# Decoder layer on eight cores: the mix product in two column parts, its rows turned by a diagonal and accumulated onto the own rows

### What is the reference?

```python
def rmsnorm(x, g):
    xf = x.astype(jnp.float32)
    y = xf * lax.rsqrt(jnp.mean(xf * xf, axis=-1, keepdims=True) + EPS)
    return (y * g.astype(jnp.float32)).astype(x.dtype)
...
def reference(x, g_mix_pre, w_in, w_pool, pool_scale, rel_bias, g_pool_out, g_attn_out,
              w_out, g_mix_post, g_mlp_pre, w_up, w_down, g_mlp_post):
    b, s, _ = x.shape
    for i in range(DEPTH):
        h = rmsnorm(x, g_mix_pre[i])
        z = h @ w_in[i]
        u, q, k, v = jnp.split(z, [POOL_WIDTH, POOL_WIDTH + ATTN_WIDTH,
                                   POOL_WIDTH + 2 * ATTN_WIDTH], axis=-1)
        y_pool = rmsnorm(pool_mixer(u, w_pool[i], pool_scale[i]), g_pool_out[i])
        y_attn = moba_attention(q.reshape(b, s, N_HEADS, HEAD_DIM),
                                k.reshape(b, s, N_HEADS, HEAD_DIM),
                                v.reshape(b, s, N_HEADS, HEAD_DIM), rel_bias)
        y_attn = rmsnorm(y_attn, g_attn_out[i])
        mix = jnp.concatenate([y_pool, y_attn], axis=-1) @ w_out[i]
        x = x + rmsnorm(mix, g_mix_post[i])
        h = rmsnorm(x, g_mlp_pre[i])
        ff = jnp.square(jax.nn.relu(h @ w_up[i])) @ w_down[i]
        x = x + rmsnorm(ff, g_mlp_post[i])
    return x
```

### What does the change do?

The products with the second half of w_out are made in two parts of 256 columns, each in a bank of its own, so the first part is scaled, added and squared while the second is multiplied; the mean square adds both squares. The own rows are turned into banks 6 and 7 ahead of the mean, and the mix's rows are multiplied by a diagonal of their scale (`diag_mix`) and added there, in place of x1s and its transposes. The last bank of w_down's sum is multiplied by its gain row in two halves, with the mean between them. Fill matmuls go from 8 and 5 to 2. Three blocks of `direct` change places, and some splits of w_up (`up_hi(22)`, the second half of `up_lo(20)`) come later.

```diff
--- before.py
+++ after.py
@@ -113,7 +113,7 @@
         q_tok = mixed[:].rearrange("p g t -> p (g t)")
         u_tok = mix[0:REACH, :]
         y_chan, y_sq = mgg[:, 0:HALF // 2], mgg[:, HALF // 2:]
-        x1s = q_blocks[:, :, :].rearrange("p c n -> p (c n)")
+        diag_mix = reverse[:]
         h2T = bias[:, :, :].rearrange("p b n -> p (b n)")[:, 0:KC * TOK].bitcast(F16).rearrange(
             "p (c a t) -> p c a t", a=2, t=TOK)
         aT = hT[:, 0, :, :].rearrange("p c n -> p (c n)").bitcast(F32).rearrange("p (f t) -> p f t", t=TOK)
@@ -133,7 +133,7 @@
         neg_max, row_sum, row_inv = stat[:, 9:13], stat[:, 13:17], stat[:, 17:21]
         ss_half, mean, r_row = stat[:, 21:27], stat[:, 27:33], stat[:, 33:39]
         shifted = stat[:, 39:43]
-        s_own, s_inv, r_mix_s, r_hidden = stat[:, 43:44], stat[:, 44:45], stat[:, 45:46], stat[:, 46:47]
+        s_own, s_inv, r_hidden = stat[:, 43:44], stat[:, 44:45], stat[:, 46:47]
         gT = stat[:, 48:48 + G_COLUMNS]
         g_ws, g_up_ws = stat[:, 76:76 + KC], stat[:, 84:84 + KC]
 
@@ -167,8 +167,8 @@
         pv_mm, attn_squared, yT_attn = sem("pv_mm"), sem("attn_squared"), sem("yT_attn")
         squared, sum_mm, mean_ready, r_ready = sem("squared"), sem("sum_mm"), sem("mean_ready"), sem("r_ready")
         s_ready, own_scaled = sem("s_ready"), sem("own_scaled")
-        mix_pool_mm, mix_pool_ready, mix_mm, mix_ready, mix_gained, x1s_ready, x1_ready, r_hidden_ready = (
-            sem(n) for n in ("mix_pool_mm", "mix_pool_ready", "mix_mm", "mix_ready", "mix_gained", "x1s_ready",
+        mix_pool_mm, mix_pool_ready, mix_mm, mix_ready, mix_gained, diag_mix_ready, x1_ready, r_hidden_ready = (
+            sem(n) for n in ("mix_pool_mm", "mix_pool_ready", "mix_mm", "mix_ready", "mix_gained", "diag_mix_ready",
                              "x1_ready", "r_hidden_ready"))
         h2T_mm, h2_hi, h2_lo, h2_direct = sem("h2T_mm"), sem("h2_hi"), sem("h2_lo"), sem("h2_direct")
         relu_done, sq_done, aT_mm, a_ready = (
@@ -253,8 +253,8 @@
         def direct(u):
 
             places = {24: (raw_slot(19), raw_free(19)), 25: (slot_f32(V_SLOT), (pv_mm, 1)),
-                      26: (raw_slot(20), raw_free(20)), 27: (slot_f32(OUT_SLOTS[2]), (mix_mm, 1)),
-                      28: (slot_f32(OUT_SLOTS[3]), (mix_mm, 1)), 29: (raw_slot(21), raw_free(21)),
+                      26: (slot_f32(OUT_SLOTS[2]), (mix_mm, 2)), 27: (slot_f32(OUT_SLOTS[3]), (mix_mm, 2)),
+                      28: (raw_slot(20), raw_free(20)), 29: (raw_slot(21), raw_free(21)),
                       30: (raw_slot(22), raw_free(22)), 31: (raw_slot(23), raw_free(23))}
             return places[u] if u in places else (slot_f32(FREED[u - 32]), (unit_used, u - 31))
 
@@ -281,7 +281,7 @@
         def score_bank(p):
             return bank[4 + p]
 
-        q_bank, u_bank, mix_bank = bank[2], bank[3], bank[0]
+        q_bank, u_bank = bank[2], bank[3]
         y_pool_bank = bank[0]
         qT_bank = mix_pool_bank = ff_bank = bank[2]
         mixed_bank = pv_bank = bank[3]
@@ -296,14 +296,18 @@
         def gain_of(column):
             return gT[:, column:column + NPAIR].unsqueeze(2).broadcast_to([P, NPAIR, TOK])
 
+        def mix_part(half):
+
+            return bank[half][:, 0:HALF // 2]
+
         def h2_blocks(pair):
-            return bank[pair][:, 0:2 * P].rearrange("p (b h t) -> p h b t", b=2, h=2)
+            return bank[6 + pair][:, 0:2 * P].rearrange("p (b h t) -> p h b t", b=2, h=2)
 
         def h2_parts(part, pair):
             return h2T[:, :, part, :].rearrange("p (h b) t -> p h b t", h=2)[:, :, 2 * pair:2 * pair + 2, :]
 
         def h2_last(pair):
-            return bank[pair][:, 0:2 * P].rearrange("p (b h t) -> p b h t", b=2, h=2)[:, :, 1, :]
+            return bank[6 + pair][:, 0:2 * P].rearrange("p (b h t) -> p b h t", b=2, h=2)[:, :, 1, :]
 
         def a_blocks(g):
             return bank[g % 2][:].rearrange("p (b h t) -> p h b t", b=4, h=2)
@@ -576,15 +580,17 @@
             nc.scalar.activation(y_sq, pv_bank[:, 0:HALF // 2], ACT.Square, scale=1 / HALF ** 0.5).then_inc(attn_squared, 1)
             up_hi(20, 1, 2)
             up_hi(21, 0, 1)
-            act.wait_ge(mix_ready, 1)
-            square(1, mix[:], junk[:, 0:HALF], 1 / D ** 0.5)
+            for half in range(2):
+                part = slice(half * HALF // 2, (half + 1) * HALF // 2)
+                act.wait_ge(mix_ready, half + 1)
+                square(1 + 3 * half, mix[:, part], junk[:, part], 1 / D ** 0.5)
             up_hi(21, 1, 2)
-            up_hi(22)
             for pair in range(2):
                 act.wait_ge(h2T_mm, pair + 1)
                 nc.scalar.activation(h2_parts(0, pair), h2_blocks(pair), ACT.Copy).then_inc(h2_hi, 1)
+            up_hi(22)
             act.wait_ge(x1_ready, 1)
-            act.wait_ge(squared, 2)
+            act.wait_ge(squared, 3)
             square(2, mix[:], junk[:, 0:HALF], 1 / D ** 0.5)
             up_hi(23)
 
@@ -603,7 +609,7 @@
             for g in range(NGROUP):
                 relu_op(g)
             act.wait_ge(ff_mm, 1)
-            act.wait_ge(squared, 3)
+            act.wait_ge(squared, 4)
             square(3, ff_bank[:], junk[:, 0:HALF], 1 / D ** 0.5)
             act.wait_ge(out_ready, 1)
             act.dma_start(out[:, HALF:], mix[TOK:, :]).then_inc(y_stored, 16)
@@ -750,26 +756,24 @@
             up_lo(19, 1, 2)
             mean_square(M_ATTN, EPS)
             up_lo(20, 0, 1)
-            up_lo(20, 1, 2)
-            dve.wait_ge(mix_mm, 1)
             dve.wait_ge(mix_pool_ready, 1)
             dve.wait_ge(r_ready, M_ATTN + 1)
-            nc.vector.scalar_tensor_tensor(out=mix[:], in0=mix_bank[:], scalar=r_row[:, M_ATTN:M_ATTN + 1], in1=mixp[:],
-                                           op0=ALU.mult, op1=ALU.add).then_inc(mix_ready, 1)
-            dve.wait_ge(mix_ready, 1)
+            for half in range(2):
+                dve.wait_ge(mix_mm, half + 1)
+                part = slice(half * HALF // 2, (half + 1) * HALF // 2)
+                nc.vector.scalar_tensor_tensor(out=mix[:, part], in0=mix_part(half), scalar=r_row[:, M_ATTN:M_ATTN + 1],
+                                               in1=mixp[:, part], op0=ALU.mult, op1=ALU.add).then_inc(mix_ready, 1)
+            dve.wait_ge(mix_ready, 2)
             dve.wait_ge(row_ready, 1)
             nc.vector.tensor_tensor(mgg[:], mix[:], rows[:, R_MIX_POST, :], ALU.mult).then_inc(mix_gained, 1)
             mean_square(M_MIX, EPS)
             dve.wait_ge(r_ready, M_MIX + 1)
-            link(nc.vector.tensor_tensor(r_mix_s, r_row[:, M_MIX:M_MIX + 1], s_own, ALU.mult))
+            nc.vector.tensor_scalar(diag_mix, ident[:], r_row[:, M_MIX:M_MIX + 1], s_own, ALU.mult,
+                                    ALU.mult).then_inc(diag_mix_ready, 1)
             dve.wait_ge(mix_gained, 1)
             dve.wait_ge(own_scaled, 1)
-            for pair in range(2):
-                part = slice(pair * 2 * P, (pair + 1) * 2 * P)
-                nc.vector.scalar_tensor_tensor(out=x1s[:, part], in0=mgg[:, part], scalar=r_mix_s,
-                                               in1=x_own_s[:, part], op0=ALU.mult, op1=ALU.add).then_inc(x1s_ready, 1)
-
-            dve.wait_ge(squared, 2)
+
+            dve.wait_ge(squared, 3)
             nc.vector.scalar_tensor_tensor(out=mix[:], in0=mgg[:], scalar=r_row[:, M_MIX:M_MIX + 1], in1=x_own[:],
                                            op0=ALU.mult, op1=ALU.add).then_inc(x1_ready, 1)
             for pair in range(2):
@@ -777,6 +781,7 @@
                 nc.vector.tensor_tensor(h2_parts(1, pair), h2_blocks(pair), h2_parts(0, pair),
                                         ALU.subtract).then_inc(h2_lo, 1)
             mean_square(M_X1, EPS)
+            up_lo(20, 1, 2)
             up_lo(21)
             up_lo(22)
             dve.wait_ge(r_ready, M_X1 + 1)
@@ -793,10 +798,14 @@
 
             dve.wait_ge(ff_mm, 1)
             dve.wait_ge(row_ready, NROW)
-            dve.wait_ge(squared, 4)
-            nc.vector.tensor_tensor(mgg[:], ff_bank[:], rows[:, R_MLP_POST, :], ALU.mult).then_inc(ff_scaled, 1)
-            mean_square(M_FF, EPS)
-            dve.wait_ge(ff_scaled, 1)
+            dve.wait_ge(squared, 5)
+            for half in range(2):
+                part = slice(half * HALF // 2, (half + 1) * HALF // 2)
+                nc.vector.tensor_tensor(mgg[:, part], ff_bank[:, part], rows[:, R_MLP_POST, part],
+                                        ALU.mult).then_inc(ff_scaled, 1)
+                if half == 0:
+                    mean_square(M_FF, EPS)
+            dve.wait_ge(ff_scaled, 2)
             dve.wait_ge(r_ready, M_FF + 1)
             nc.vector.scalar_tensor_tensor(out=mix[:], in0=mgg[:], scalar=r_row[:, M_FF:M_FF + 1], in1=mix[:],
                                            op0=ALU.mult, op1=ALU.add).then_inc(out_ready, 1)
@@ -820,7 +829,7 @@
             def fill(n):
 
                 for _ in range(n):
```

(62 more changed lines are left out.)

### Where does the old version spend its time?

The page is one execution under the profiler, slowest core; times in us unless marked ns, Lnnn a source line. Parts: engine busy times, 40 slices in busy tenths (PEclk is TensorE's granted clock), DMA queues, the critical chain, the costliest instruction groups (busy, mean ns, idle before and its releaser), DMA issues.

```text
span 163.2 us, 2237 instructions; the slowest of 8 cores (162.0 to 163.2 us)
## 1 busy us (share of the span) xinstructions
PE 147.8 (91%) x885; PEld 68.6 (42%) x885; DVE 74.3 (46%) x100; ACT 72.4 (44%) x96; POOL 17.6 (11%) x44
## 2 busy tenths in 40 slices
PE   6999999999999999999998989999999999766640
PEld 2289344344446444633554655555334333121110
DVE  0027999889042877869456764931202000000021
ACT  3396989855468465494929494050023000000010
POOL 6247000030300010100001204200000000000010
PEclk9999999999999999999999999999999999999996
DMA  3999999999999999999998999999999999999602
GB/s 124 253 303 321 345 342 349 347 301 333 306 297 279 399 328 309 318 349 337 346 331 321 317 289 311 317 327 353 313 359 325 357 353 341 323 355 302 228 0 64
DMA packets 8849, 49.70 MB, mean 305 GB/s; under 512 B 1042, under 2 KB 1699, under 8 KB 3848
## 3 DMA queue, kind: packets, MB, share of 16 engines
q1 hardware_dynamic: 8540, 49.02, 90.7%
q0 software_dynamic: 160, 0.40, 1.2%
q10 hardware_dynamic: 140, 0.15, 0.3%
HBM read 49.29 MB, written 0.27 MB: 304 GB/s over the span
## 4 chain that ended last, share of the span: by engine, by line
PE 49%; issue 36%; DMA 4%; ACT 3%; POOL 2%; DVE 2%; POOLq 0%; SPq 0%; DVEq 0%
PE bank L850 13%; PE bank L883 11%; DMA x_tok<-in_x_dram 4%; PE bank L937 4%; PE bank L866 4%; PE bank L816 2%; PE bank L891 2%; PE bank L860 2%; PE bank L823 2%; PE bank L1020 2%; POOL stat L435 2%; PE bank L827 1%; ACT split L482 1%; PE bank L892 1%; PE bank L921 1%
## 5 line engine op out<-in xcount | busy, mean ns | idle before, releaser
L642 DVE SCALAR_TENSOR_TENSOR split<-raw,stat,split 128x1024 f16<-128x1024 f32 (+1 forms) x12 | 21.6, 1816 | 5.2 <-ACT split L482 5.2
L1058 PE MATMUL bank<-split,hT 128*64 128x512 f32 x88 | 20.1, 597 | 3.9 <-DMA split<-in_w_down_dram 3.9
L850 PE MATMUL bank<-hT,split 128*128 128x512 f16 x96 | 22.0, 379 | 0.4 <-DVE split L633 0.4
L883 PE MATMUL bank<-split,hT 128*128 128x512 f16 x96 | 21.9, 379 | 0.0
L633 DVE SCALAR_TENSOR_TENSOR split<-raw,stat,split 128x1024 f16<-128x1024 f32 (+1 forms) x17 | 19.9, 1216 | 1.3 <-ACT split L472 1.3
L472 ACT ACTIVATE split<-raw,stat 128x1024 f16<-128x1024 f32 (+1 forms) x17 | 17.7, 1090 | 3.9 <-DMA raw<-in_w_in_dram 3.8
L482 ACT ACTIVATE split<-raw,stat 128x1024 f16<-128x1024 f32 (+1 forms) x14 | 19.1, 1385 | 0.0
L435 POOL TENSOR_TENSOR stat<-stat 128x1 f32<-128x1 f32 x6 | 6.3, 1056 | 108.9 <-DVE stat L666 108.9
L507 ACT ACTIVATE prob<-bank 128x512 f32<-128x512 f32 x1 | 0.6, 597 | 32.8 <-PE bank L1058 32.8
L797 DVE TENSOR_TENSOR mgg<-bank,rows 128x512 f32<-128x512 f32 x1 | 0.7, 692 | 30.8 <-ACT prob L507 30.8
L850 PEld LDWEIGHTS bank<-hT,split 128*128 128x128 f16 x96 | 9.2, 98 | 12.3 <-issue 1.8
(11 more groups left out here) (136 smaller groups left out, 165.4 us busy)
## 6 DMA issues: line engine op xcount, KB each, us to landing
raw<-in_w_up_dram SPq DMA_DIRECT2D x13, 1024.0 KB, 14.6
split<-in_w_down_dram SPq DMA_DIRECT2D x11, 1024.0 KB, 23.5
raw<-in_w_in_dram SPq DMA_DIRECT2D x8, 1024.0 KB, 13.1
split<-in_w_out_dram SPq DMA_DIRECT2D x4, 1024.0 KB, 19.0
raw<-in_w_down_dram SPq DMA_DIRECT2D x3, 1024.0 KB, 9.8
x_tok<-in_x_dram SPq DMA_DIRECT2D x4, 512.0 KB, 7.0
x_tok<-in_w_up_dram SPq DMA_DIRECT2D x2, 1024.0 KB, 12.1
split<-in_w_up_dram SPq DMA_DIRECT2D x1, 1024.0 KB, 13.8
```

The lines of the kernel that those rows point to most:

```text
L642: nc.vector.scalar_tensor_tensor(out=to[:, 1, part], in0=raw_slot(u)[:, part], scalar=g_up_ws[:, c:c + 1], in1=to[:, 0, part], op0=ALU.mul ...
L850: ins = nc.tensor.matmul(score_bank(p)[:], in_chunk(S_K, w, c)[:, p * P:(p + 1) * P], hT[:, a, c, :], start=c == 0 and n == 0, stop=c == K ...
L883: ins = nc.tensor.matmul(v_bank(t)[:], hT[:, a, c, t * P:(t + 1) * P], in_chunk(S_V, w, c), start=c == 0 and n == 0, stop=c == KC - 1 and ...
L1058: ins = nc.tensor.matmul(ff_bank[h * TOK:(h + 1) * TOK, :], aT[:, c, :], direct(u)[0][:, place:place + HALF], start=c == 0, stop=u == UNIT ...
```

### How fast was the old version?

| | us |
|---|---|
| median of 3 runs | 166.13 (164.91 to 166.19) |
| the profiled execution's own time | 165.01 |
| its span on the slowest core | 163.2 (cores 162.0 to 163.2) |
| busy in the span: TensorE matmul | 147.8 (91%) |
| VectorE | 74.3 (46%) |
| ScalarE | 72.4 (44%) |
| GpSimd | 17.6 (11%) |
| HBM read | 49.29 MB, 304 GB/s over the span |

### What did the forecast say?

The prediction took the weight stream to bound the kernel. Earlier w_up and later w_down issue counted 0, the tail minus 0.3 us: 166.13 to 165.8, put at 165.7 us given the runs' spread, range 164.5 to 166.7.

### What happened to the run time?

The kernel now needs 1.2% more time.

| | before | the change |
|---|---|---|
| median of 4 executions, us | 165.66 (164.91 to 166.19) | 167.50 (167.04 to 168.43) |
| ratio to before, 95% interval | | 1.0125 (1.007 to 1.018) |
| the profiled execution, us | 165.01 | 167.40 |
| its spans by core, us | 162.0 to 163.2 | 162.7 to 165.6 |

The change made the kernel slower by 1.25%.

The account below looks back on a forecast made before the run.

Parts of the forecast that it names:

- The bound: Whole kernel: the weight stream's last landing, about 155.4 us, plus a short tail sets the end, not the mix stage's length.
- The step that failed: Weight stream: four 1 MB blocks queued at 92.2 us, 3.2 us each, last until about 105 us; no gap, worth 0.
- The issue: First w_down block, behind the remainder of w_up's ninth chunk: issued near 100 us instead of 92.2; worth 0.
- TensorE was to start w_up some 1 us earlier: End of the mix stage: w_up could start some 1 us before 96.90 us, only lengthening later DMA waits; worth 0.
- The tail's term: Kernel's end: the 0.69 us product is halved and about 0.3 us of it runs beside GpSimd; minus 0.3 us.
- The way to slower: Raw buffers freed late by VectorE, queue dry for 2 to 3 us near 105 us: 168.5 us; slower by over 1%, 0.06.

### Why was the prediction wrong?

The main cause of the 1.25% is the late issue of the first w_down block, which left the weight stream without work for a while. The half split that frees the raw buffer for the first w_down block was moved behind the mean of the new row, the block's issue went from 92.2 to 102.8 us on the slowest core, and the DMA engines were busy for 0.40 instead of 1.01 of the stretch from 100 to 105 us. Over all cores they were busy for 0.84 instead of 1.00 of the stretch from 100 to 108 us, or 1.3 us less. The kernel before with only that split moved late (and the three places that go with it) took 1.0135 of its time (1.005 to 1.022), with the clock at 1.00 through the mix stage. That is as much as the whole change, and it is the experiment that carries the cause. The changed kernel with only that split put back took 1.0027 (0.997 to 1.008) by the four fastest of its ten executions; the median of all ten was 167.33 us. Taken on cores whose clock was 0.985 or more in the mean, the spans go from a median of 162.4 us to 163.8 in the change and 164.0 with the late split alone, and back to 162.6 with the split put back: 1.4 us, beside the 1.84 us between the medians 165.66 and 167.50. How the late issue turns into that much isn't fully shown: with the split late alone the engines lost only 0.5 us in the 8 us of the hole, and the end came 2.0 us later.

- **The bound was read rightly.** The prediction said that the stream sets the end and the mix stage does not. After the change TensorE still waits for each w_down block, 0.75 to 1.69 us at a time from 143 us on.
- **The step that failed: that the four blocks queued ahead of the first w_down block last until about 105 us, so that there is no gap and the later issue is worth 0.** It counted four whole blocks at 92.2 us, at 3.2 us each. On the slowest core 395 GB/s flowed to 95 us, 316 to 100, and 360 and 148 in the two us after: 2.8 x 0.395 + 5 x 0.316 + 0.36 + 0.15 = 3.2 MB, or 3.05 blocks of 1.049 MB. So nearly one of the four had landed already. At 2.9 to 3.1 us each the three lasted until about 101.5 us, not 105.
- **The issue was put too early.** The prediction had it near 100 us. It came at 101.0 to 104.0 us over the cores: the mean at 101.43 us, 1.28 us of split, and on cores 1 and 4 a lower clock ahead of the mean, where the stretch from the first w_up product to the mean took 4.82 us and 3.13 on the other six.
- **The time from the issue to the flow was left out.** Issued at 102.82 us, the block left the engines at 0.00 for 103 to 104 us and at 0.52 for the us after: 1.2 us at least. The Trainium skill, in the page "DMA: Bandwidth & Descriptors", section "Specifications", puts the first byte of a transfer issued by SyncE at about 0.6 us; this trace shows more, and the measurement decides.
- **TensorE was to start w_up some 1 us earlier, and did not.** From the first mix product to the first w_up product it was 10.0 us before (86.89 to 96.90) and 10.2 after (86.39 to 96.61), and 10.2 too on the six cores whose clock did not fall. Since the stream sets the end, this cost nothing by itself. Two stretches of the timelines, the change first and then the kernel before, from the sums of the mean square (L939, L929) to the turned rows (L1034, L1005):

```profile
92.69 0.61 PE L832 MATMUL bank<-ident 128*128 128x128 f32 x4
...
93.14 0.50 PE L939 MATMUL bank<-stat,halves_sum 128*128 128x1 f32 x4
...
94.50 0.35 DVE L771 TENSOR_SCALAR reverse<-ident,stat 128x128 f32<-128x128 f32 x1 [0.67 <-POOL stat L439]
...
95.00 1.13 PE L1034 MATMUL bank<-reverse,mgg 128*128 128x128 f32 x8 [0.30 <-DVE reverse L771]
```

```profile
93.11 0.28 PE L929 MATMUL bank<-stat,halves_sum 128*128 128x1 f32 x2
...
94.44 0.88 DVE L769 SCALAR_TENSOR_TENSOR q_blocks<-mgg,stat,x_own_s 128x256 f32<-128x256 f32 x2
...
95.59 0.60 PE L1005 MATMUL bank<-ident,q_blocks 128*128 128x128 f32 x4
```

The squares of both parts were ready at 92.3 us, but TensorE was still turning the own rows and filling, and began the sums at 93.14, against 93.11 before. Behind the mean, VectorE's part fell from 0.16 and 0.88 us to 0.35, while the four products with the diagonal take 1.13 us where the four transposes took 0.60.

- **The tail's term had its sign and two thirds of its size:** minus 0.3 us was forecast, minus 0.20 measured (3.09 to 2.89 us from the squares to the store).
- **The way to slower was named and given too little.** The prediction's strongest opposite case was a queue that runs dry for 2 to 3 us near 105 us, with 168.5 us; that is what happened, with a hole of 3 us on the slowest core from 101.5 us, less on the others, and a time of 167.5 us. It had a chance of 6%. The case hung on one number, how much was still queued, and the rows at hand gave it only roughly.
- **The fewer fill matmuls were left out of the sum, and are a probable second cost.** The prediction gave them no term. In the change the clock fell in the mix stage on two cores of the profiled execution, 1 and 4, at 0.78 and 0.69 from 95 to 100 us; they had the longest spans, 165.5 and 165.6 us against 162.7 to 164.7, and the fall put the mean, and so the late issue, off by another 1.7 us. Over four executions the cores with a mean clock of 0.95 to 0.985 ended at 165.4 us and the others at 163.8. With the fills alone cut, on another chip, the kernel took 1.028 of the time of before (1.022 to 1.033), with two or four cores at a mean clock under 0.95 in each execution. None of the changed kernel's 32 spans shows such a clock, and kernels with all the fills back showed it more often still, so this figure isn't the price of the fills in the change. On the cores with a mean clock of 0.95 to 0.985 the median span with the fills alone cut was 163.9 us, against 162.5 at full clock in the kernel before. How the 1.84 us divide between the late split and the clock isn't settled. The change with its split put back still loses to the kernel before: all its executions together had a median of 167.33 us against 165.09 on the same chip.

### What carries over to other kernels?

In a kernel bound by its weight stream, the instructions that free a buffer are on the path even when nothing near them is: follow each load back to what frees its place before moving that work behind a latency chain. Count what is queued in bytes from the windows up to the moment of the last issue, not in whole blocks, and add the time from issue to flow. A shorter stage off the path is worth nothing. Price the removal of fill matmuls as a change of its own, over several executions and cores: here more cores had a lowered clock without them, and putting them back into a latency chain cost time as well. And where a change moves both a load and the clock, compare the spans of single cores at the same clock: the time of the slowest core mixes the two.

### What did the runs show of the hardware?

- After a hole the rate per core did not come back at once: 310 GB/s from 100 to 120 us with the late split alone, against 328 without. Why isn't settled.
